# Opening work on TensorE, split loads, and a new order of keys and gates in a streaming encoder step

## The diff under test

TensorE multiplies the matrix of 1/1024 with itself, 12 times before the first gate block and twice after each of the first two, into a bank of PSUM that nothing reads then. The history columns of blocks 0 and 1 are loaded from ScalarE's queue, the own columns of block 0 go first on SyncE's, and the first weight tile goes out ahead of block 2. ScalarE loads its table before the first data. GpSimd squares blocks 0 and 1 and adds nothing; ScalarE and VectorE do the other squares and all additions, some between the blocks of x and some behind them, the high and low part of the second weight tile ahead of the late ones. The statistics' product stands between the two halves of keys 1. Keys 2 come ahead of the gates, in the PSUM pair of the statistics, and pairs of later units are renumbered. The rounding of the third weight tile comes ahead of the logarithm.

```diff
-        POOL_SQ = 3
-        F_GL, F_ST, F_K, F_Z, F_Q, F_R = 0, 2, (1, 3, 6, 9), (4, 5, 7, 8), 10, 12
+        POOL_SQ = 2
+        F_GL, F_ST, F_K, F_Z, F_Q, F_R = 0, 2, (1, 3, 4, 7), (5, 6, 8, 9), 10, 12
...
+        def pair(u):
+
+            return u if u < 4 else (2, 0, 1, 3)[u % 4]
+
+        def pair_free(pe, u):
+
+            if u == F_K[2]:
+                pe.wait_ge(log_ms, 1)
+            elif u >= 4:
+                pe.wait_ge(front_free, u - 4 if u < 7 else u - 3)
...
         def front_sp(sp):
+            sp.dma_start(X[:, 0, :], A["x_act"][:, 0, :]).then_inc(s_x[0], 16)
             sp.dma_start(GIN[:, :, :], A["w_gl"]).then_inc(s_gl, 16)
-            for i in range(KT):
+            sp.dma_start(X[:, 1, :], A["x_act"][:, 1, :]).then_inc(s_x[1], 16)
+            load_tiles(sp, 0, 1)
+            for i in range(2, KT):
                 sp.dma_start(X[:, i, :], A["x_act"][:, i, :]).then_inc(s_x[i], 16)
                 sp.dma_start(XF[:, i, :], A["x_hist"][:, i, :]).then_inc(s_x[i], 16)
-                if i == 1:
-                    load_tiles(sp, 0, 1)
             load_tiles(sp, 1, 2)
...
+            def warm_up(n):
+
+                for _ in range(n):
+                    pe.matmul(PS[:, 7, 0:128], ONED[:, :], ONED[:, :], start=True, stop=True)
+
+            pe.wait_ge(ones_set, 1)
+            warm_up(12)
             pe.wait_ge(xl0, 1)
             AHEAD = 2
             for k in range(AHEAD):
                 first_gate(k)
+                warm_up(2)
             for k in range(KT):
                 mm = first_keys(k)
-                if k + AHEAD < KT:
+                if k + AHEAD < KT - 1:
                     first_gate(k + AHEAD)
+                elif k == KT - 2:
+                    first_gate(KT - 1)
 
             mm.then_inc(front_full, 2)
-            pe.wait_ge(ones_set, 1)
-            pe.wait_ge(ss0, KT - POOL_SQ)
-            for p in range(2):
-                mm = pe.matmul(PS[:, 2 * F_ST + p, 0:part_n(p)], ONED[:, :], SS[:, part(p)], start=True, stop=True)
-            mm.then_inc(front_full, 1)
+
+            def statistics():
+                pe.wait_ge(ones_set, 2)
+                pe.wait_ge(ss0, KT - 1)
+                for p in range(2):
+                    mm = pe.matmul(PS[:, 2 * F_ST + p, 0:part_n(p)], ONED[:, :], SS[:, part(p)], start=True, stop=True)
+                mm.then_inc(front_full, 1)
+
             def later_keys(h):
-                if F_K[h] >= 4:
-                    pe.wait_ge(front_free, F_K[h] - 3)
+                pair_free(pe, F_K[h])
                 two_parts(F_K[h], T_K + h)
 
-            later_keys(1)
+            out = [PS[:, 2 * pair(F_K[1]) + p, 0:part_n(p)] for p in range(2)]
+            fm(pe, T_K + 1, out[0], XFH, XFL, ALL)
+            statistics()
+            fm(pe, T_K + 1, out[1], XH, XL, ALL).then_inc(front_full, 1)
+            later_keys(2)
             pe.wait_ge(low_lo, 1)
             for h in range(H):
                 u = F_Z[h]
 
-                pe.wait_ge(front_free, u - 3)
+                pair_free(pe, u)
                 for p in range(2):
-                    mm = pe.matmul(PS[:, 2 * (u % 4) + p, 0:part_n(p)], GW[:, DK * h:DK * h + DK], GLS[:, part(p)],
+                    mm = pe.matmul(PS[:, 2 * pair(u) + p, 0:part_n(p)], GW[:, DK * h:DK * h + DK], GLS[:, part(p)],
                                    start=True, stop=True)
                 mm.then_inc(front_full, 1)
-                if h % 2:
-                    later_keys(2 + h // 2)
+                if h == 1:
+                    later_keys(3)
             for u in range(F_Q, FRONT):
-                pe.wait_ge(front_free, u - 3)
+                pair_free(pe, u)
                 for p in range(2):
-                    fm(pe, T_Q + 2 * (u - F_Q) + p, PS[:, 2 * (u % 4) + p, 0:N0], XH, XL, ALL).then_inc(qr_used, 1)
...
         def front_act(act):
             act.dma_start(NW[:, :], A["vectors"]).then_inc(s_vec, 16)
+            for i in range(2):
+                act.dma_start(XF[:, i, :], A["x_hist"][:, i, :]).then_inc(s_x[i], 16)
+            act.wait_ge(ones_set, 2)
+            load_table(act, ACT.Ln)
             act.wait_ge(s_vec, 16)
...
                 act.activation(XH[:, k, :], X[:, k, :], ACT.Copy, scale=NW[:, c:c + 1]).then_inc(xh0, 1)
                 if k == 1:
                     round_to(act, 0)
-            for k in range(POOL_SQ, KT):
-                act.activation(SQ0[:, k, 0:HIST], XF[:, k, :], ACT.Square)
-                act.activation(SQ0[:, k, HIST:T], X[:, k, :], ACT.Square).then_inc(sq_a, 1)
+                if 4 <= k < KT - 1:
+                    square_first(act, k - 2)
             round_to(act, 1)
+            for k in range(KT - 3, KT):
+                square_first(act, k)
             act.wait_ge(s_con, 32)
             act.activation(GW[:, :], G2[:, :], ACT.Copy).then_inc(g2_hi, 1)
 
+            round_to(act, 2)
             act.wait_ge(ones_set, 2)
             act.wait_ge(front_full, F_ST + 1)
             for p in range(2):
@@ -767,7 +801,6 @@
             act.activation(RB[:, :], RB2[:, :], ACT.Exp, scale=-0.5).then_inc(rstd, 1)
             act.wait_ge(rstd, 1)
             act.activation(RB2[:, :], RB2[:, :], ACT.Exp, scale=-1.0).then_inc(rb2, 1)
-            round_to(act, 2)
             act.wait_ge(front_free, 1)
...
                 mm.then_inc(z_abs, 1)
+                if h == 1:
+                    round_to(act, 7)
...
+        def square_first(act, k):
+            act.activation(SQ0[:, k, 0:HIST], XF[:, k, :], ACT.Square)
+            act.activation(SQ0[:, k, HIST:T], X[:, k, :], ACT.Square).then_inc(sq_a, 1)
...
                 mm.then_inc(xl0, 1)
                 if k == 1:
                     rest_to(v, 0)
-
-            for k in range(POOL_SQ, KT):
-                v.wait_ge(sq_a, k - POOL_SQ + 1)
-                if k == POOL_SQ:
-                    v.wait_ge(sq_p, 2 * POOL_SQ - 1)
-                else:
-                    v.wait_ge(ss0, k - POOL_SQ)
-                v.tensor_tensor(SS[:, :], SS[:, :] if k > POOL_SQ else SQ0[:, 0, :], SQ0[:, k, :], ALU.add).then_inc(ss0, 1)
+                if 4 <= k < KT - 1:
+                    add_first(v, k - 3)
             rest_to(v, 1)
+            for k in range(KT - 4, KT):
+                add_first(v, k)
 
             v.wait_ge(g2_hi, 1)
             v.tensor_tensor(GW[32:64, :], G2[32:64, :], f32(GW[32:64, :]), ALU.subtract)
+            rest_to(v, 2)
             v.wait_ge(rstd, 1)
             for p in range(2):
                 mm = v.tensor_tensor(GLF[:, part(p)], PS[0:GROWS, 2 * F_GL + p, 0:part_n(p)], RB[0:GROWS, part(p)], ALU.mult)
@@ -925,7 +961,7 @@
...
-            rest_to(v, 2)
             keys(1)
+            rest_to(v, 3)
+            keys(2)
...
-                if h % 2:
-                    rest_to(v, T_K + 3 + h // 2)
-                    keys(2 + h // 2)
-            rest_to(v, T_Q + 1)
+                if h == 1:
+                    rest_to(v, T_Q + 2)
+                    keys(3)
+            rest_to(v, T_Q + 3)
...
+        def add_first(v, k):
+
+            if k < POOL_SQ:
+                v.wait_ge(sq_p, POOL_SQ)
+            else:
+                v.wait_ge(sq_a, k - POOL_SQ + 1)
+            if k > 1:
+                v.wait_ge(ss0, k - 1)
+            v.tensor_tensor(SS[:, :], SS[:, :] if k > 1 else SQ0[:, 0, :], SQ0[:, k, :], ALU.add).then_inc(ss0, 1)
...
         def front_pool(pool):
-            pool.memset(ONED[:, :], 1.0 / D)
-            pool.memset(ONEH[:, :], 1.0 / DV).then_inc(ones_set, 1)
+            pool.memset(ONED[:, :], 1.0 / D).then_inc(ones_set, 1)
+            pool.memset(ONEH[:, :], 1.0 / DV)
             pool.memset(EPSC[:, 0:1], EPS)
             pool.memset(EPSC[:, 1:2], DK * EPS).then_inc(ones_set, 1)
             for k in range(POOL_SQ):
                 pool.wait_ge(s_x[k], 32)
                 pool.tensor_tensor(SQ0[:, k, 0:HIST], XF[:, k, :], XF[:, k, :], ALU.mult)
                 pool.tensor_tensor(SQ0[:, k, HIST:T], X[:, k, :], X[:, k, :], ALU.mult).then_inc(sq_p, 1)
-            for k in range(1, POOL_SQ):
-                pool.wait_ge(sq_p, POOL_SQ + k - 1)
-                pool.tensor_tensor(SQ0[:, 0, :], SQ0[:, 0, :], SQ0[:, k, :], ALU.add).then_inc(sq_p, 1)
```

More of the change, by code:

```diff
@@ L542, in two_parts @@
                 for p, (hi, lo) in enumerate(((XFH, XFL), (XH, XL))):
-                    mm = fm(pe, n, PS[:, 2 * (u % 4) + p, 0:part_n(p)], hi, lo, ALL)
+                    mm = fm(pe, n, PS[:, 2 * pair(u) + p, 0:part_n(p)], hi, lo, ALL)
                 mm.then_inc(front_full, 1)
@@ L592, in front_pe @@
                 u = F_Z[h]
-                pe.wait_ge(front_free, u - 3)
+                pair_free(pe, u)
                 for p in range(2):
-                    mm = pe.matmul(PS[:, 2 * (u % 4) + p, 0:part_n(p)], GW[:, DK * h:DK * h + DK], GLS[:, part(p)],
+                    mm = pe.matmul(PS[:, 2 * pair(u) + p, 0:part_n(p)], GW[:, DK * h:DK * h + DK], GLS[:, part(p)],
```

(26 more changed lines are left out.)

## The program it belongs to

```python
def rmsnorm(x, g):
    xf = x.astype(jnp.float32)
    y = xf * lax.rsqrt(jnp.mean(xf * xf, -1, keepdims=True) + EPS)
    return (y * g.astype(jnp.float32)).astype(x.dtype)

def gla_mixer(h, s0, w_in, w_g2, b_g2, g_onorm, w_out):
    ...
    p = h @ w_in
    q, k, v, r, gl = jnp.split(p, [QK_W, 2 * QK_W, 2 * QK_W + V_W, 2 * QK_W + 2 * V_W], axis=-1)
    log_a = jax.nn.log_sigmoid((gl @ w_g2 + b_g2).astype(f32)) / GLA_TAU
    ...
```

## Where the time went without the edit

| | before |
|---|---|
| time, median of 3 runs (lowest to highest) | 557.59 us (557.58 to 557.61) |
| profiled execution: its own time; span of the slowest core, core 5 | 562.05 us; 560.5 us |
| spans of the cores | 553.3 to 560.5 us |
| median span and granted clock, cores 0 to 3 / cores 4 to 7 | 553.8 us, 0.997 / 559.0 us, 0.982 |
| busy share: TensorE, VectorE, ScalarE, GpSimd | 96%, 76%, 63%, 27% |
| chain that ended last, by engine | PE 88%, ACT 4%, DVE 3%, issue 2%, DMA 1% |
| TensorE busy in 5 to 10, 10 to 15, 15 to 20, 20 to 25 us | 1.75, 3.80, 4.15, 5.00 us |
| moved by DMA in the same stretches | 202, 271, 281, 340 GB/s |
| TensorE's waits in the first 120 us: for the high part of x; for its low part | 8.0 us (6.3 the longest); 1.5 us |

### One profiled run, no edit

One profiled execution on the slowest core, in us unless ns is written; L12 is line 12 of the kernel. 1 busy time (PEld: TensorE's weight loads), 2 busy tenths in 40 slices (PEclk: granted clock), 3 DMA queues, 4 the chain that ended last, 5 costly groups with the idle time before them and its releaser, 6 DMA issues.

```text
span 560.5 us, 11882 instructions; the slowest of 8 cores (553.3 to 560.5 us)
## 1 busy us (share of the span) xinstructions
PE 537.9 (96%) x3681; PEld 480.2 (86%) x3681; DVE 426.4 (76%) x733; ACT 352.7 (63%) x634; POOL 152.6 (27%) x274
## 2 busy tenths in 40 slices
PE   3999999999999999999999999999998989999995
PEld 2899999999999999999999999999977645565652
DVE  2868744887978648999999995078576677998994
ACT  4675642453448657676767664177466689988974
POOL 3100500313300224555555540021280001423231
PEclk9999899999999988999999999998999999999999
DMA  7955542112031798455555545565559999999901
GB/s 187 311 182 156 173 147 76 44 34 77 11 104 77 200 336 290 155 185 165 177 170 172 167 136 169 165 192 177 190 173 262 314 298 334 333 328 328 315 5 30
DMA packets 30926, 102.92 MB, mean 184 GB/s; under 512 B 3814, under 2 KB 6298, under 8 KB 30864
## 3 DMA queue, kind: packets, MB, share of 16 engines
q1 hardware_dynamic: 30032, 100.78, 57.4%
q0 software_dynamic: 656, 1.29, 0.8%
q10 hardware_dynamic: 176, 0.09, 0.1%
HBM read 100.30 MB, written 1.95 MB: 182 GB/s over the span
## 4 chain that ended last, share of the span: by engine, by line
PE 88%; ACT 4%; DVE 3%; issue 2%; DMA 1%; SPq 0%; ACTq 0%; DVEq 0%
PE ps L505 36%; PE ps L1247 12%; PE ps L659 8%; PE ps L1889 5%; PE ps L1918 5%; PE ps L1185 4%; PE ps L1422 3%; PE ps L1885 2%; PE ps L548 2%; ACT w_hi L478 1%; DVE w_lo L487 1%; DMA w_raw<-in_w_tiles 1%; PE ps L700 1%; PE ps L730 1%; PE ps L677 1%
## 5 line engine op out<-in xcount | busy, mean ns | idle before, releaser
L487 DVE TENSOR_TENSOR w_lo<-w_raw,w_hi 128x1024 fp32r<-128x1024 f32 (+1 forms) x173 | 204.5, 1212 | 9.2 <-ACT w_hi L478 9.0
L478 ACT ACTIVATE w_hi<-w_raw 128x1024 fp32r<-128x1024 f32 (+1 forms) x173 | 173.5, 1036 | 14.3 <-PE ps L505 12.0
L505 PE MATMUL ps<-x_act_hi,w_hi 128*128 128x274 f32 x488 | 144.5, 296 | 0.0
L505 PE MATMUL ps<-x_act_lo,w_hi 128*128 128x274 f32 x488 | 143.8, 295 | 0.0
L505 PE MATMUL ps<-x_act_hi,w_lo 128*128 128x274 f32 x488 | 143.5, 294 | 0.0
L505 PEld LDWEIGHTS ps<-x_act_lo,w_hi 128*128 128x128 f32 x488 | 95.3, 195 | 0.1
L505 PEld LDWEIGHTS ps<-x_act_hi,w_hi 128*128 128x128 f32 x488 | 95.0, 195 | 0.1
L505 PEld LDWEIGHTS ps<-x_act_hi,w_lo 128*128 128x128 f32 x488 | 95.0, 195 | 0.0
L1247 PE MATMUL ps<-gated_hi,w_hi 128*128 128x274 f32 x176 | 51.8, 294 | 0.0
L1247 PE MATMUL ps<-gated_lo,w_hi 128*128 128x274 f32 x176 | 51.8, 294 | 0.0
L1247 PE MATMUL ps<-gated_hi,w_lo 128*128 128x274 f32 x176 | 51.7, 294 | 0.0
(11 more groups left out here) (332 smaller groups left out, 1182.8 us busy)
## 6 DMA issues: line engine op xcount, KB each, us to landing
w_raw<-in_w_tiles SPq DMA_DIRECT2D x176, 512.0 KB, 7.4
w_raw<-in_w_tiles SPq DMA_DIRECT2D x8, 384.0 KB, 3.5
x_act<-in_x_act SPq DMA_DIRECT2D x8, 137.0 KB, 4.3
x_hist<-in_x_hist SPq DMA_DIRECT2D x8, 127.0 KB, 5.8
consts<-in_consts SPq DMA_DIRECT2D x1, 731.0 KB, 10.7
sample_state<-in_state_gla SPq DMA_DIRECT2D x1, 512.0 KB, 6.6
out_gla_p<-prompt_state_new SPq DMA_DIRECT2D x1, 512.0 KB, 3.2
out_gla_s<-sample_state_new SPq DMA_DIRECT2D x1, 512.0 KB, 4.0
```

The lines of the kernel that those rows point to most:

```text
L478: act.activation(WH[HSLOT[m]][:, 0:width(m)], WRAW[SLOT[m]][:, 0:width(m)], ACT.Copy).then_inc(w_hi, 1)
L487: v.tensor_tensor(WL[SLOT[m]][:, 0:w], WRAW[SLOT[m]][:, 0:w], f32(WH[HSLOT[m]][:, 0:w]), ALU.subtract)\
L505: mm = pe.matmul(out, w[SLOT[n] if w is WL else HSLOT[n]][:, c], x[:, k, cols], start=k == 0 and a == 0, stop=k == KT - 1 and a == 2)
```

## Expected

The front was taken as bound first by supply, then by TensorE. Rate 1.6 us plus supply 2.5 us made 4.1 us, less some tenths for new waits: 553.8 us, 8 in 10 between 551.8 and 556.0.

## Measured

New time over old: 0.9947, so faster.

The changed kernel takes 554.9 us (median of 7 runs) where the kernel before takes 557.59 us; the ratio is 0.9947, 95% interval 0.9931 to 0.9963, so 0.53% or about 3 us less (the two medians differ by 2.7 us). Two of the 7 runs, of 576.7 and 599.67 us, fell into a slower state in which some cores show a lower granted clock, and the ratio leaves them out.

The account below looks back on a forecast made before the run.

Parts of the forecast that it names:

- VectorE's supply: Opening: less GpSimd work saves VectorE about 2 us, earlier weight tile perhaps 1 us, against three added additions; 2.5 us net.
- an earlier first weight tile: Opening, loads: the change brings the first weight tile earlier, perhaps 1 us, counted within the 2.5 us net.
- The fast rate of TensorE: Opening: dummy products bring the fast rate by the keys' start; about 16 of 64 matmuls cost 0.1 us less each, 1.6 us.
- The statistics behind half of the keys of head 1: Opening: the squares' matrix product moves behind half of the second head's keys, hiding late additions; no size of its own.
- The keys of head 2 ahead of the gates: After the opening: gives TensorE work while statistics become gate operands; no gain, since no wait stood there before.
- The slower end, a late third weight tile: Third tile, rounded before the logarithm, lands at 29 us: TensorE waits some 3 us; with longer lowered clock 559.0 us; slower 0.05.
- the new waits: Deduction from the summed gain of 4.1 us: some tenths of a microsecond, place not given.
- a microsecond saved in the opening is worth about one of the whole: Premise, before 25.6 us: TensorE stays on the chain of waits almost without a break from 15.85 us to the end.

Follow-up runs that it names:

- the gap filled: The changed kernel with 12 and 4 dummy products behind the first two gate blocks instead of 2 and 2; ratio 0.9968 (0.9936 to 0.9999).

## Afterwards

### Why the prediction was right in its direction and too large

**Main cause.** The gain comes first of all from taking work off GpSimd. Before, GpSimd squared three blocks of x and added them, and its additions stretched the low parts of x that VectorE computed beside them from 0.49 to 1.56 us; TensorE waited for these. With only this part of the change in the kernel before, the time fell by 0.26% (ratio 0.9974, 0.9960 to 0.9987), about 1.5 us, half of the gain. With the whole change but this part undone, 0.11% of the 0.53% was left, so four fifths were gone (ratio 0.9989, 0.9978 to 0.9999), and TensorE again stood for 1.46 us behind a low part of 1.55 us. The Trainium skill, "SBUF — State Buffer", section "Who interferes with whom", says that a VectorE instruction with two SBUF inputs contends with a GpSimd instruction that reads SBUF. The traces agree: the low part reads x and its high part, both in SBUF, and took 3 times as long beside an addition of GpSimd. In every profiled execution with these additions each core has a low part of 1.5 us or more; in those without them no low part of blocks 2 to 7 takes over 0.51 us on any core. The end of the opening follows: before, the low part of the fourth block's own columns was done at 16.6 us in the mean of the cores, and the last matmul of the opening started 7.9 us later; in the changed kernel it was done at 14.0 us, and that matmul started 8.0 us later.

**VectorE's supply, forecast at 2.5 us net.** The cause was right, and the size fair for its main piece: 2 us on VectorE were forecast for dropping GpSimd's additions and one of its squares; that is worth 1.5 us of the time by itself and 2.3 us (0.9989 against 0.9947) when taken from the whole. The forecast also gave perhaps 1 us to an earlier first weight tile. This piece was not there: the tile landed at 9.8 us before and after, in the mean of the cores, and with the loads of before put back the kernel kept its gain (0.9953, 0.9935 to 0.9970). The three additions that VectorE took in between the low parts are 0.70 us each and fell where it would have waited: the low parts of blocks 5 to 7 were done 1.0 to 1.1 us after their high parts, like those of blocks 0 and 1, which have no addition beside them.

**The fast rate of TensorE, forecast at 1.6 us.** This is the step that failed. The forecast was that the dummy products let the keys begin at the fast rate, and that 16 matmuls then cost 0.1 us less each. Without the products the changed kernel took the same time (0.9951 against 0.9947), and the products alone gave the kernel before nothing that can be measured (0.9993, 0.9981 to 1.0005). Two things stood against the term. First, the rate did not last: on the slowest core TensorE waited 1.8 us for block 1 of x, and from 11 to 14 us its granted clock was 0.50, the level of 1.2 GHz, just as the keys began. The Trainium skill, "TensorE: Matmul & The Clock Gate", section "What's actually happening", says that the throttled state is the default and activity releases it; the trace agrees: the clock fell to 0.50 behind that wait, and read 0.98 from 14 to 15 us, when TensorE had been busy without a break from 12 us. Second, the products took time ahead of real work: the last two stand in front of the keys, which began at 12.2 us with the products and at 11.6 us without them (means of the 8 cores, like the figures from the traces up to the end of this paragraph). From there to the end of the opening TensorE starts 72 products; 9 of them with the products and 16 without them came at the distance of half rate, some 0.1 us too long each. So 0.7 us were saved and 0.5 us spent, and the last matmul of the opening started at 22.0 us instead of 22.2 us. With so many dummy products that the clock stayed at 1.00, only 3 came at that distance and that matmul started at 21.3 us, so a rate that lasts was worth 0.9 us there, about half of the forecast; the time (0.9968, 0.9936 to 0.9999) does not resolve it. In the kernel before, the products alone left 12 of 22 at that distance, but TensorE waited 2.3 us for low parts where it had waited 1.6 us, and the keys began 1.1 us later, about half of it because the first weight tile landed later in that execution. So the forecast counted the saved rate in full, where a part of it went into the products themselves and a part into waits for VectorE.

**The statistics behind half of the keys of head 1.** The forecast said that moving the product of the squares there hides late additions. With the product put back in front, the time stayed (0.9948, 0.9930 to 0.9966) and the point at which keys 0 to 2 and gates 0 and 1 are done moved by 0.5 us, from 35.9 to 36.4 us: little was left to hide, as VectorE was no longer late.

**The keys of head 2 ahead of the gates, forecast at nothing.** Not tried alone. The trace of before speaks for little: behind the first two gates stood 0.11 us of issue, and keys 2 took 6.16 us there where keys 1 took 5.92 us: by these numbers an estimate of 0.3 us.

**The slower end, a late third weight tile.** The forecast feared a tile that lands as late as 29 us. It did not come: on the slowest core of the changed kernel its rounding began at 25.54 us, and TensorE needed it at about 29.9 us. No longer stretch of lowered clock followed in that execution either.

**The sum.** 4.1 us were forecast and about 3 us measured (2.7 us between the medians): without the 1.6 us of rate and with the rest somewhat larger than 2.5 us less the new waits. So it is partly luck that 554.9 us lies within 1.1 us of the forecast: one term was too large, and the other too small. The premise that a microsecond saved in the opening is worth about one of the whole held: keys 0 to 2 and gates 0 and 1 were done 2.5 us earlier.

The other half of the gain, beside the 1.5 us of GpSimd's part alone, belongs to no single one of the parts that were tried: the change is as fast without the dummy products, with the loads of before, or with the statistics back in front. With GpSimd's part alone the opening ended at 23.2 us, with all but the dummy products or all but the new loads at 22.2 and 21.7 us. Whether these two stand in for each other there is not shown, since no run leaves out both; x also landed 0.4 to 1.0 us later in the execution of GpSimd's part alone than in that with all but the new loads. What the order of keys and gates, ScalarE's early table and the place of the late squares add stays open.

### What to carry to other kernels

When TensorE waits for an engine, see first whether an instruction of that engine takes longer there than elsewhere in the same trace, and what runs beside it: here 1.56 us against 0.49 us named the cause. Savings of rate and of supply do not simply add up: a faster engine can wait longer for its data, as here 2.3 us instead of 1.6 us. Dummy products also stand in the way of real work. Here a wait of 1.8 us behind the dummy products was enough for the clock to fall to 0.50, so such products are worth trying alone before they are credited with anything.

### What the runs showed of the hardware

Who pays for the contention differs from pair to pair; in both pairs here it is the instruction that began second. In the kernel before, timeline of core 5:

```profile
11.77 0.61 POOL L1100 TENSOR_TENSOR squares_first<-x_hist 128x254 f32<-128x254 f32 x1 [1.77 <-DMA x_hist<-in_x_hist]
...
12.18 1.28 DVE L487 TENSOR_TENSOR w_lo<-w_raw,w_hi 128x1024 fp32r<-128x1024 f32 x1 [1.48 <-ACT w_hi L478]
...
12.33 1.62 POOL L1101 TENSOR_TENSOR squares_first<-x_act 128x274 f32<-128x274 f32 x1
```

Beside the weight's low part, which had begun before it, it was GpSimd's square that grew, to 1.62 us, where the same square of block 1 took 0.64 us; VectorE's 1.28 us is near its usual 1.2 us. Beside GpSimd's additions, the first of which began just before the low part (14.10 and 14.16 us), it was VectorE that grew.

A wait of TensorE in the middle of the kernel can cost the clock as well: with the gap filled, one core of eight waited 2.5 us near 195 us, ran at a granted clock of 0.50 from about 198 to 201 us, and had a span of 555.6 us where the others had at most 552.3 us.
